# Causal mask of the first attention moved from a mask matmul to a DVE and a POOL operation

## The chip, the cores and the metric

The kernel runs on one core of a Trainium2 chip. Its time is the device time of one execution in microseconds (us); three runs of the kernel before gave 2786.08, 2787.8 and 2792.44 us, median 2787.8 us. The engines are PE (TensorE, matmul), PEld (its weight loads, a row of its own in the trace), DVE (VectorE), ACT (ScalarE), POOL (GpSimd) and SP (which issues most DMAs). They run their own instruction streams and wait for each other by semaphores.

## The reference, cut to what matters

Two transformer blocks on 1024 tokens of width 1024. The change touches only the attention of the first block: 8 heads of width 64, and for query t the keys s < t (strictly causal) get weights by "stick breaking":

```
z = q_i @ k.T / sqrt(64)                       # per head, 128 queries x all keys
mask = k_pos[None, :] < t_pos[:, None]
log_fail = where(mask, log_sigmoid(-z), 0)     # masked keys count as "fail = 1"
suffix = reverse_cumsum(log_fail) - log_fail   # over the keys after s
a = where(mask, exp(log_sigmoid(z) + suffix), 0)
out = a @ v
```

Written without logarithms this is: beta = sigmoid(z), fail = sigmoid(-z), left = the product of fail over all later keys, and weight = beta * left. At masked places fail must be 1 and beta must be 0.

## The kernel before, in words

Attention is worked through in 96 chunks (CHUNKS, L322). A chunk is one head, one block of 128 queries and up to 512 keys. The eight heads form four pairs j; `par` is the head in its pair. For one pair there are 24 chunks: per head, four chunks of the second half of the queries against its own half of keys (widths 128, 256, 384, 512), the same four query blocks against the first half of keys (`before`, all 512 wide, no mask needed), and later four chunks of the first half of the queries (again 128 to 512 wide). So 64 of the 96 chunks hold the diagonal block, always as their last 128 keys, and 32 don't.

The engines share the work of chunk i:

- PE, `score` (L841 to L862): two matmuls (L853 with high parts, L856 with the low part of k) write z to a PSUM bank, and for the 64 diagonal chunks a third one (L860) adds a table of 0 and -1e30 to the last 128 columns. The semaphore event "z" comes with the last of them.
- ACT (L1676, L1680): fail = sigmoid(-z), then beta = sigmoid(z), both into SBUF.
- DVE (L2702): a scan over fail from the last key to the first gives left. For 32 chunks ACT then copies the scan's last column to `carry` (L1695), where the `before` chunk of the same queries starts.
- POOL (L3809): beta = beta * left, in place.
- PE (`turn_weights`, L766): transposes of the weight; ACT (L1689) and DVE (L2713) split the result into a high and a low part, weight_hi and weight_lo; PE (`mix`, L887, L889) multiplies these with v.

The steps are software-pipelined by a written loop: in round i PE does score(i+1), transposes of chunk i-2 and a mix of an older group of four; ACT and DVE do fail, beta and scan of chunk i and weight_hi, weight_lo of chunk i-2. Between them each engine takes pieces of a "filler": the projection of q, k and v for the next pair (`qkv_steps`; L801, L802, L804 on PE), and during the last pair a part of the pooling projection (`pool_steps`; L829, L830, L832). The filler's results come back to the other engines: ACT cuts q and k into high parts (L1616, L1623, L1624), DVE makes the scaled copies and the low parts (L2615 raw, L2622 for q, L2631 for k_low, L2639 v_raw, L2647 v_parts), and PE transposes v_raw (again L766). POOL makes w_lo, the low part of a weight (L3759), first in some rounds, and then the product of chunk i. Each engine does its own list strictly in order.

At the end of the stage DVE adds the last output rows (L2723), and from there begins the pooling part.

Of the kernel before, what the change touches and what calls it, by code (L numbers as in the profile page):

```python
# [9 lines left out]
BF16 = mybir.dt.bfloat16  # L10
ACT = mybir.ActivationFunctionType
ALU = mybir.AluOpType
AX = mybir.AxisListType

P = 128
# [4 lines left out]
HALF = 512  # L20
NH = T // HALF
EPS = 1e-6
NEG = -1e30
# [43 lines left out]
def constants():  # L67

    p, j = np.arange(P)[:, None], np.arange(P)[None, :]
    table = np.zeros((P, N_CONST), np.float32)  # L70

    def put(name, value):
        table[:, CONST[name]:CONST[name] + value.shape[1]] = value

    put("ident", (p == j).astype(np.float32))
    put("ones", np.ones((P, P), np.float32))
    k2 = np.arange(2 * P)[None, :]
    masks = np.where(j >= p, NEG, 0.0).astype(np.float32)
    half = AT_DIM // 2
    rot = np.zeros((P, P), np.float32)  # L80
    for to in range(P):
        d = to % AT_DIM
        rot[to + half if d < half else to - half, to] = -1.0 if d < half else 1.0
    late = np.concatenate([
        rot,
        np.where((k2 > p) & (k2 <= p + P), 0.0, NEG).astype(np.float32),
        np.where(p > j, NEG, 0.0).astype(np.float32),
    ], axis=1)
    counts = np.concatenate([1.0 / np.minimum(np.arange(16) + 1, w) for w in WINDOWS])
    put("inv_count", np.broadcast_to(counts.astype(np.float32), (P, 64)))  # L90
    inv = (np.float32(10000.0) ** (-np.arange(half, dtype=np.float32) / np.float32(half))).astype(np.float32)
    ang = (np.arange(T, dtype=np.float32)[None, :] * inv[:, None]).astype(np.float32).astype(np.float64)
    cos, sin = np.cos(ang).astype(np.float32), np.sin(ang).astype(np.float32)
    rope = np.concatenate([np.tile(cos, (4, 1)), np.tile(sin, (4, 1))], axis=1)
    return table, masks, late, np.ascontiguousarray(rope)
# [226 lines left out]
CHUNKS = mixing_chunks()  # L322
# [25 lines left out]
def two_blocks(nc, io, known=None):  # L348
    with ExitStack() as ctx:
        S = Signals(nc, ctx, known)  # L350
# [11 lines left out]
        def sb(name, shape, dt=F32):  # L362
            return sb_in(ctx, name, shape, dt)
# [2 lines left out]
        consts = sb("consts", [P, N_CONST])  # L366
        vecs = sb("vecs", [P, N_VEC])
        ident_bf = sb("ident_bf", [P, P], BF16)
        causal_bf = sb("causal_bf", [P, P], BF16)
        mod = sb("mod", [P, 6 * KD])  # L370
        gain = sb("gain", [P, 4 * KD])
        final_gain = sb("final_gain", [P, 4, KD])
# [14 lines left out]
        masks = sb_in(first, "masks", [P, P])  # L387
# [6 lines left out]
        q_both = [sb_in(attn, f"q_both{par}", [P, T], F32R) for par in range(2)]  # L394
        k_twice = [sb_in(attn, f"k_twice{par}", [P, T], F32R) for par in range(2)]
        k_low = sb_in(attn, "k_low", [P, T], F32R)
# [4 lines left out]
        beta = [sb_in(attn, f"beta{i}", [P, HALF]) for i in range(4)]  # L401
        fail = [sb_in(attn, f"fail{i}", [P, HALF + 1]) for i in range(2)]
# [175 lines left out]
        def block_of(b):  # L578
            return slice(b * P, (b + 1) * P)
# [92 lines left out]
        def tensor(e):  # L672
            w = Await(S, e)
# [167 lines left out]
            def score(i):  # L841
                j, par, g, before, n, first, blocks = CHUNKS[i]
                z = bank(i % 2)[:, 0:blocks * P]
                if i >= 2:
                    w.wait_ge("beta", i - 2)
                else:
                    w.wait_ge("raw", (0, 1, 0))
                half, keys, rows = first // 4, slice(first * P, (first + blocks) * P), head_rows(par)
                w.wait_ge("q_hi", (j, g, par))
                w.wait_ge("q_lo", (j, g, par))  # L850
                w.wait_ge("k_hi", (j, half, par))
                w.wait_ge("k_twice", (j, half, par))
                e.matmul(z, q_both[par][:, block_of(n)], k_twice[par][:, keys], start=True, stop=False,  # L853
                         skip_group_check=True)
                w.wait_ge("k_lo", (j, half, par))
                made = e.matmul(z, q_both[par][rows, block_of(n)], k_low[rows, keys], start=False, stop=before,  # L856
                                skip_group_check=True)
                if not before:
                    w.wait_ge("mask", "causal")
                    made = e.matmul(z[:, (blocks - 1) * P:], ident_bf[:, :], causal_bf[:, :], start=False, stop=True,  # L860
                                    skip_group_check=True)
                made.then_inc(*S.of("z", i))  # L862

            def turn_weights(i):
                blocks = CHUNKS[i][6]
# [31 lines left out]
            for i in range(len(CHUNKS) + MIX_AFTER + 4):  # L897
                j, step = divmod(i, PER_PAIR)
# [593 lines left out]
            n = take("w_up2")  # L1492
# [1062 lines left out]
        def vector(e):  # L2555
            w = Await(S, e)
# [37 lines left out]
                if k >= 1:  # L2594
                    add_square("a", k, norm_row[:, :], tmp[:, (k - 1) % 2, :])
            w.wait_ge("in_masks", 0)
            e.tensor_copy(causal_bf[:, :], masks[:, :]).then_inc(*S.of("mask", "causal"))
            w.wait_ge("in_const", 0)
            e.tensor_copy(ident_bf[:, :], const("ident")).then_inc(*S.of("mask", "ident"))
            inverse("a", norm_row, tmp[:, 1, :])  # L2600
# [83 lines left out]
            for i in range(len(CHUNKS) + MIX_AFTER + 5):  # L2684
                j, step = divmod(i, PER_PAIR)
                if step == 0 and j < 4:
                    for _ in filler:
                        pass
                    filler = qkv_steps(j + 1) if j < 3 else pool_steps()
                if i < len(CHUNKS):  # L2690
                    before, n, width = CHUNKS[i][3], CHUNKS[i][4], CHUNKS[i][6] * P
                    first = HALF - width
                    w.wait_ge("fail", i)
                    if i >= 3:
                        w.wait_ge("weight", i - 3)
                        if (i - 3) in carried:
                            w.wait_ge("carry", i - 3)
                    if before:
                        w.wait_ge("carry", i - 4)
                    at = first if i in carried else first + 1  # L2700
                    after = fail[i % 2][:, at:HALF + 1][:, ::-1]
                    e.tensor_tensor_scan(left[i % 3][:, at:HALF + 1][:, ::-1], after, after,  # L2702
                                         carry[:, n % 4:n % 4 + 1] if before else 1.0, ALU.mult,
                                         ALU.min).then_inc(*S.of("left", i))
                next(filler, None)
                if 0 <= i - 2 < len(CHUNKS):
                    t = i - 2
                    n, blocks, q = CHUNKS[t][4], CHUNKS[t][6], t // 4
                    hi = weight_hi[q % 2][:, 0:blocks, block_of(n % 4)]
                    w.wait_ge("weight_hi", t)  # L2710
                    if q >= 2:
                        w.wait_ge("mixed", q - 2)
                    e.tensor_tensor(weight_lo[q % 2][:, 0:blocks, block_of(n % 4)],  # L2713
                                    bank(2 + t % 2)[:, 0:blocks * P].rearrange("p (b t) -> p b t", t=P),
                                    hi.bitcast(F32), ALU.subtract).then_inc(*S.of("weight_lo", t))
                q, b = divmod(i - 4 - MIX_AFTER, 4)
                if b == 3 and q >= 0 and (QUADS[q][2] == 0 or QUADS[q][3]):
                    o = sum_of(q)
                    j2, par, g = SUMS[o]
                    rows, cols = head_rows(par), half_of(g)  # L2720
                    y_rows = yb_raw[rows, j2, cols]
                    w.wait_ge("y_part", o)
                    e.tensor_tensor(y_rows, y_rows, bank(4 + o % 2)[rows, :], ALU.add).then_inc(*S.of("y", o))  # L2723
                next(filler, None)
                if j < 3 and step in (16, 17):
                    cut_q(j + 1, 1, step - 16)
                elif j < 3 and step in (18, 19):
                    cut_k(j + 1, 1, step - 18)
                elif j < 4 and step in (0, 1):
                    cut_k(j, 0, step)  # L2730
                elif j < 4 and step in (2, 3):
                    cut_q(j, 0, step - 2)
# [1014 lines left out]
        def gpsimd(e):  # L3747
# [50 lines left out]
            for i in range(len(CHUNKS)):  # L3798
                j, step = divmod(i, PER_PAIR)
                if step == 0 and j < 4:  # L3800
                    for _ in filler:
                        pass
                    filler = qkv_steps(j + 1) if j < 3 else pool_steps()
                next(filler, None)
                width = CHUNKS[i][6] * P
                kept = beta[i % 4][:, 0:width]
                w.wait_ge("left", i)
                w.wait_ge("beta", i)
                e.tensor_tensor(kept, kept, left[i % 3][:, HALF + 1 - width:HALF + 1],  # L3809
                                ALU.mult).then_inc(*S.of("weight", i))  # L3810
                next(filler, None)
# [702 lines left out]
```

## Time and profile before

| | |
|---|---|
| median of 3 runs | 2787.8 us |
| profiled execution, its own time | 2786.96 us |
| span of the profile | 2785.2 us |
| first attention stage, from the start of the profile | about 52 to 333 us |
| PE busy in the span | 2668.6 us (96%) |
| DVE, ACT, POOL busy in the span | 59%, 40%, 39% |
| mask matmuls (L860) | 64, all between 52.4 and 321.5 us |

The busy share of PE counts matmuls whose ends are modelled, so it is an upper view of it; what decides a stage is which wait ends last there. In the first attention PE is close to always busy, but at the borders between two pairs of heads it waits for other engines.

### The profile page before, as it was taken

To read this page: it belongs to the slowest core of one execution; us is meant where nothing else is said; L and a number is where in the kernel's file an instruction comes from. 1 tells how busy PE (TensorE), PEld (TensorE's weight loads), DVE (VectorE), ACT (ScalarE), POOL (GpSimd) and SP (SyncE) were. 2 spreads that over 40 slices of the span, in tenths; PEclk is the share of its full clock that TensorE was granted. 3 is DMA by queue.
4 is the path that set the end of the run, shared out by engine and by line. 5 is a ranking of instruction groups with operands and counts; after the bars stand their busy time and mean duration, and the time that the engine had idled before them with its cause. 6 is when DMAs were issued, how large, how long until landed. Compare 5 with 4: busy or idle time off the path is not lost.

```text
span 2785.2 us, 31774 instructions
## 1 busy us (share of the span) xinstructions
PE 2668.6 (96%) x12096; PEld 2135.2 (77%) x12096; DVE 1634.5 (59%) x1877; ACT 1111.0 (40%) x1888; POOL 1079.3 (39%) x705
## 2 busy tenths in 40 slices
PE   8999989999999999999999999999987999999997
PEld 6666768888778888888877678778756888888885
DVE  6777776652855555555663646527367465565656
ACT  6666521113533333233353433455344433343343
POOL 2444422224444444344444321123445444444445
PEclk9999999999999999999999999999999999999999
DMA  3000034433111111111212111122321111111113
GB/s 120 23 24 24 3 122 154 153 118 114 38 46 61 46 61 61 46 46 61 70 44 101 62 39 38 43 70 72 121 83 32 59 46 46 61 46 61 60 46 136
DMA packets 72055, 185.03 MB, mean 66 GB/s; under 512 B 7384, under 2 KB 20952, under 8 KB 71776
## 3 DMA queue, kind: packets, MB, share of 16 engines
q1 hardware_dynamic: 71904, 183.01, 19.9%
q8 instruction: 96, 1.57, 0.2%
q14 instruction: 55, 0.45, 0.1%
HBM read 167.71 MB, written 15.27 MB: 66 GB/s over the span
## 4 chain that ended last, share of the span: by engine, by line
PE 81%; DVE 9%; issue 3%; ACT 3%; POOL 2%; DMA 1%; SPq 0%; DVEq 0%; POOLq 0%; ACTq 0%
PE psum_mem L998 27%; PE psum_mem L704 17%; PE psum_mem L1038 16%; PE psum_mem L766 2%; PE psum_mem L1190 2%; PE psum_mem L1195 2%; PE psum_mem L1192 2%; PE psum_mem L750 2%; PE psum_mem L801 1%; PE psum_mem L856 1%; PE psum_mem L804 1%; PE psum_mem L802 1%; PE psum_mem L1267 1%; POOL w_lo L3759 1%; PE psum_mem L1232 1%
## 5 line engine op out<-in xcount | busy, mean ns | idle before, releaser
L3851 POOL TENSOR_TENSOR w_lo<-w_raw,w_hi 128x512 fp32r<-128x512 f32 x298 | 434.1, 1463 | 498.1 <-ACT w_hi L1789 497.6
L3759 POOL TENSOR_TENSOR w_lo<-w_raw,w_hi 128x1024 fp32r<-128x1024 f32 (+2 forms) x105 | 236.1, 2249 | 636.5 <-ACT w_hi L1559 591.3
L1789 ACT CAST w_hi<-w_raw 128x512 fp32r<-128x512 f32 x298 | 182.5, 620 | 297.8 <-PE psum_mem L998 115.4
L998 PE MATMUL psum_mem<-h_hi,w_hi 128*128 128x512 f32 x672 | 265.0, 394 | 15.0 <-ACT norm_row L2426 8.5
L998 PE MATMUL psum_mem<-h_hi,w_lo 128*128 128x512 f32 x672 | 264.0, 393 | 0.6 <-POOL w_lo L3851 0.6
L998 PE MATMUL psum_mem<-h_lo,w_hi 128*128 128x512 f32 x672 | 263.8, 393 | 0.0
L704 PE MATMUL psum_mem<-h_hi,w_hi 128*128 128x512 f32 x736 | 234.8, 400 | 14.0 <-ACT h_hi L1593 8.8
L704 PE MATMUL psum_mem<-h_hi,w_lo 128*128 128x512 f32 x736 | 230.0, 394 | 3.5 <-POOL w_lo L3759 3.5
L704 PE MATMUL psum_mem<-h_lo,w_hi 128*128 128x512 f32 x736 | 230.7, 395 | 2.6 <-DVE h_lo L3483 2.2
L1559 ACT CAST w_hi<-w_raw 128x1024 fp32r<-128x1024 f32 (+2 forms) x105 | 100.2, 954 | 270.9 <-PE psum_mem L704 242.5
L704 PEld LDWEIGHTS psum_mem<-h_hi,w_hi 128*128 128x128 f32 x736 | 138.7, 191 | 47.3 <-ACT h_hi L1593 8.8
L704 PEld LDWEIGHTS psum_mem<-h_hi,w_lo 128*128 128x128 f32 x736 | 139.7, 190 | 35.1 <-POOL w_lo L3759 5.6
L704 PEld LDWEIGHTS psum_mem<-h_lo,w_hi 128*128 128x128 f32 x736 | 139.7, 190 | 34.6 <-DVE h_lo L3483 3.4
L2996 DVE TENSOR_TENSOR x_block<-x_block,psum_mem 128x1024 f32<-128x1024 f32 x88 | 107.3, 1219 | 93.8 <-PE psum_mem L1038 93.7
L998 PEld LDWEIGHTS psum_mem<-h_hi,w_hi 128*128 128x128 f32 x672 | 127.6, 190 | 44.3 <-ACT norm_row L2426 9.4
L998 PEld LDWEIGHTS psum_mem<-h_hi,w_lo 128*128 128x128 f32 x672 | 127.5, 190 | 27.9 <-POOL w_lo L3851 1.3
L998 PEld LDWEIGHTS psum_mem<-h_lo,w_hi 128*128 128x128 f32 x672 | 127.5, 190 | 26.8 <-DVE h_lo L2903 0.4
L3809 POOL TENSOR_TENSOR beta<-beta,left 128x128 f32<-128x128 f32 (+2 forms) x96 | 87.6, 914 | 142.5 <-DVE left L2702 141.6
L1190 PE MATMUL psum_mem<-h_hi,w_hi 128*128 128x512 f32 x272 | 113.2, 416 | 4.6 <-POOL state L3970 3.4
L3648 DVE TENSOR_TENSOR y_mem<-y_mem,psum_mem 128x1024 f32<-128x1024 f32 x72 | 87.5, 1216 | 48.1 <-PE psum_mem L1038 47.9
L1195 PE MATMUL psum_mem<-h_hi,w_lo 128*128 128x512 f32 x272 | 107.2, 394 | 0.0
L998 PE MATMUL psum_mem<-form_hi,w_hi 128*128 128x512 f32 x264 | 103.0, 390 | 3.8 <-ACT form_hi L1809 2.1
(457 smaller groups left out, 6333.2 us busy)
## 6 DMA issues: line engine op xcount, KB each, us to landing
w_raw<-in_w_up_b SPq DMA_DIRECT2D x44, 512.0 KB, 3.3
w_raw<-in_w_in_a SPq DMA_DIRECT2D x32, 512.0 KB, 3.4
ada_raw<-in_w_ada SPq DMA_DIRECT2D x64, 256.0 KB, 3.3
w_raw<-in_w_ffn_up SPq DMA_DIRECT2D x22, 512.0 KB, 3.2
w_raw<-in_w_ffn_gate SPq DMA_DIRECT2D x22, 512.0 KB, 3.3
w_raw<-in_w_ffn_down SPq DMA_DIRECT2D x22, 512.0 KB, 3.2
w_raw<-in_w_down_b SPq DMA_DIRECT2D x22, 512.0 KB, 3.3
merged<-in_w_ada SPq DMA_DIRECT2D x32, 256.0 KB, 3.2
```

Of the source, the lines that this page charges most:

```text
L704: made = e.matmul(pairs.half(use, half), wt, x[:, half_of(half)], start=at == 0 and part == 0, stop=at == len(rhs) - 1 and part == 2, skip ...
L998: made = e.matmul(out, wt, x, start=j <= DIFF_3 and k == 0 and part == 0, stop=k == KH - 1 and part == 2, skip_group_check=True)
L1038: made = e.matmul(out[:, half, :], wt, x[:, half_of(half)], start=i == 0 and part == 0, stop=i == FFN_GROUP - 1 and part == 2, skip_group_ ...
L1190: e.matmul(bank(6 + half), high, h_hi[:, k, cols], start=k == 0, stop=False, skip_group_check=True)
L1195: made = e.matmul(bank(6 + half), low, h_hi[:, k, cols], start=False, stop=k == KD - 1, skip_group_check=True)
L1559: e.copy(w_hi[:, i, 0:width], w_raw[:, i, 0:width]).then_inc(*S.of("w_hi", c))
L1789: e.copy(w_slot(w_hi, slot, of), source).then_inc(*S.of("w_hi", key))
L2996: e.tensor_tensor(x1[:, m, :], x1[:, m, :], down_banks(g, m), ALU.add).then_inc(*S.of("x1", (g, m)))
L3648: e.tensor_tensor(y[:, m, :], y[:, m, :], down_banks(g, m), ALU.add).then_inc(*S.of("y_add", (g, m)))
L3759: e.tensor_tensor(w_lo[:, i, 0:width], w_raw[:, i, 0:width], w_hi[:, i, 0:width].bitcast(F32), ALU.subtract).then_inc(*S.of("w_lo", c))
L3809: e.tensor_tensor(kept, kept, left[i % 3][:, HALF + 1 - width:HALF + 1], ALU.mult).then_inc(*S.of("weight", i))
L3851: e.tensor_tensor(w_slot(w_lo, slot, of), source, w_slot(w_hi, slot, of).bitcast(F32), ALU.subtract).then_inc(*S.of("w_lo", key))
```

## The change

The third matmul of `score` is left out, and "z" comes with the second one. The table changes from 0 / -1e30 to 1 where the key is earlier than the query and 0 elsewhere (`earlier_bf`, still 128x128 in bf16). For each of the 64 diagonal chunks DVE, ahead of the scan, replaces the last 128 columns of fail by max(earlier < 0.5, fail), which is 1 at masked places; it then waits for that result and scans. For the same chunks POOL, once beta is there, multiplies the last 128 columns of beta by the table, waits for its own result, and then waits for left as before.

```
-    masks = np.where(j >= p, NEG, 0.0).astype(np.float32)
+    masks = (j < p).astype(np.float32)
@@ score (PE)
-                made = e.matmul(z, q_both[par][rows, block_of(n)], k_low[rows, keys], start=False, stop=before,
-                                skip_group_check=True)
-                if not before:
-                    w.wait_ge("mask", "causal")
-                    made = e.matmul(z[:, (blocks - 1) * P:], ident_bf[:, :], causal_bf[:, :], start=False, stop=True,
-                                    skip_group_check=True)
-                made.then_inc(*S.of("z", i))
+                e.matmul(z, q_both[par][rows, block_of(n)], k_low[rows, keys], start=False, stop=True,
+                         skip_group_check=True).then_inc(*S.of("z", i))
@@ vector: round i, after the waits for fail, the weight of i-3 and the carry
+                    if not before:
+                        own_block = fail[i % 2][:, HALF - P:HALF]
+                        w.own("mask")
+                        e.scalar_tensor_tensor(out=own_block, in0=earlier_bf[:, :], scalar=0.5, in1=own_block,
+                                               op0=ALU.is_lt, op1=ALU.max).then_inc(*S.of("fail_kept", i))
+                        w.own("fail_kept")
@@ gpsimd: round i
+                w.wait_ge("beta", i)
+                if not CHUNKS[i][3]:
+                    own_block = beta[i % 4][:, width - P:width]
+                    w.wait_ge("mask", "causal")
+                    e.tensor_tensor(own_block, own_block, earlier_bf[:, :], ALU.mult).then_inc(*S.of("beta_kept", i))
+                    w.own("beta_kept")
                 w.wait_ge("left", i)
-                w.wait_ge("beta", i)
```

On DVE, before, in the rounds in which v_raw of the next pair is due (the scan of the 512-wide chunk, k_low, and the scan of a 128-wide one):

```order
L2631 TENSOR_TENSOR k_low<-tmp_mem,k_twice 64x512
L2702 SCALAR_TENSOR_TENSOR left<-fail 128x512
L2713 TENSOR_TENSOR weight_lo<-psum_mem,weight_hi 128x2x128
L2631 TENSOR_TENSOR k_low<-tmp_mem,k_twice 64x512
```

And the same place on DVE now (lines have moved by one to five), up to v_raw:

```order
L2626 TENSOR_TENSOR k_low<-tmp_mem,k_twice 64x512
L2699 SCALAR_TENSOR_TENSOR fail<-earlier_bf,fail 128x128
L2703 SCALAR_TENSOR_TENSOR left<-fail 128x512
L2714 TENSOR_TENSOR weight_lo<-psum_mem,weight_hi 128x2x128
L2626 TENSOR_TENSOR k_low<-tmp_mem,k_twice 64x512
L2699 SCALAR_TENSOR_TENSOR fail<-earlier_bf,fail 128x128
L2703 SCALAR_TENSOR_TENSOR left<-fail 128x128
L2634 TENSOR_TENSOR v_raw<-psum_mem,norm_row 128x512
```

Each scan of a diagonal chunk has one more operation directly ahead of it, and all that follows on DVE stands behind it.

On POOL, before, at the border between two pairs, where w_lo of a new weight is made ahead of the products:

```order
L3809 TENSOR_TENSOR beta<-beta,left 128x384
L3809 TENSOR_TENSOR beta<-beta,left 128x512
L3759 TENSOR_TENSOR w_lo<-w_raw,w_hi 128x1024
L3809 TENSOR_TENSOR beta<-beta,left 128x128
L3809 TENSOR_TENSOR beta<-beta,left 128x256
```

The same place on POOL now:

```order
L3815 TENSOR_TENSOR beta<-beta,left 128x384
L3812 TENSOR_TENSOR beta<-beta,earlier_bf 128x128
L3815 TENSOR_TENSOR beta<-beta,left 128x512
L3760 TENSOR_TENSOR w_lo<-w_raw,w_hi 128x1024
L3812 TENSOR_TENSOR beta<-beta,earlier_bf 128x128
L3815 TENSOR_TENSOR beta<-beta,left 128x128
L3812 TENSOR_TENSOR beta<-beta,earlier_bf 128x128
L3815 TENSOR_TENSOR beta<-beta,left 128x256
```

The mask product of a chunk stands between w_lo and the product with left; w_lo itself has not moved.

## Rows read from the trace of the kernel before

**Rows 1.** The page, chain that ended last: share of the span by engine.

```profile
PE 81%; DVE 9%; issue 3%; ACT 3%; POOL 2%; DMA 1%; SPq 0%; DVEq 0%; POOLq 0%; ACTq 0%
```

**Rows 2.** Busy time by stretch: length, PE, PEld, DVE, ACT, POOL, PEclk, DMA, GB/s.

```profile
52.00:333.00 281.00, 271.40 (x1289) 190.90 (x1288) 203.75 (x270) 176.11 (x405) 113.41 (x107) 0.99 0.06 20
...
276.00:280.00 4.00, 3.70 (x11) 1.97 (x10) 3.21 (x6) 2.95 (x8) 1.15 (x2) 0.67 0.00 0
280.00:284.00 4.00, 4.00 (x12) 2.65 (x11) 3.19 (x4) 3.06 (x6) 1.90 (x2) 0.50 0.00 0
```

**Rows 3.** Waits, 52 to 333 us: us in total, times, longest.

```profile
POOL beta L3809 <- DVE left L2702: 141.6, 80, 3.0
...
DVE weight_lo L2713 <- ACT weight_hi L1689: 46.2, 56, 1.6
...
ACT carry L1695 <- DVE left L2702: 10.0, 12, 1.9
...
PEld psum_mem L766 <- DVE v_raw L2639: 8.5, 6, 1.6
PEld psum_mem L853 <- ACT beta L1680: 7.4, 13, 1.5
```

**Rows 4.** Timeline of PE: a score with mask, a score without.

```profile
152.27 0.50 PE L856 MATMUL psum_mem<-k_low,q_both 64*128 64x512 f32 x1
...
152.70 0.23 PE L860 MATMUL psum_mem<-causal_bf,ident_bf 128*128 128x128 bf16 x1
...
153.06 0.39 PE L802 MATMUL psum_mem<-h_lo,w_hi 128*128 128x512 f32 x1
...
155.11 0.49 PE L856 MATMUL psum_mem<-k_low,q_both 64*128 64x512 f32 x1
...
155.87 0.40 PE L802 MATMUL psum_mem<-h_lo,w_hi 128*128 128x512 f32 x1
```

**Rows 5.** Groups by shape, 52 to 333 us: busy us, mean ns, idle before.

```profile
L860 PE MATMUL psum_mem<-causal_bf,ident_bf 128*128 128x128 bf16 x64 | 14.7, 230 | 0.0
...
L2702 DVE TENSOR_TENSOR_SCAN left<-fail 128x128 f32<-128x128 f32 x8 | 5.1, 634 | 0.1
...
L2713 DVE TENSOR_TENSOR weight_lo<-psum_mem,weight_hi 128x128 fp32r<-128x128 f32 x16 | 4.4, 278 | 5.3 <-ACT weight_hi L1689 5.3
```

**Rows 6.** Timeline of DVE and POOL, 316 to 319 us: start, us.

```profile
316.90 1.09 POOL L3809 TENSOR_TENSOR beta<-beta,left 128x512 f32<-128x512 f32 x1 [1.16 <-DVE left L2702]
...
317.06 1.21 DVE L2702 TENSOR_TENSOR_SCAN left<-fail 128x128 f32<-128x128 f32 x1
...
318.35 0.41 POOL L3809 TENSOR_TENSOR beta<-beta,left 128x128 f32<-128x128 f32 x1 [0.36 <-DVE left L2702]
```

**Rows 7.** Chain of waits, 107 to 112 us: start, us, what.

```profile
107.27 1.22 DVE left L2702
...
108.84 0.69 DVE k_low L2631
...
110.25 0.42 DVE left L2702
110.67 0.59 DVE v_raw L2639
...
111.31 0.66 PE psum_mem L766 x4
```

**Rows 8.** Chain of waits, 126 to 132 us.

```profile
128.21 0.91 DVE left L2702
129.12 0.02 issue
129.14 0.03 ACT carry L1695
...
131.43 0.51 PE psum_mem L853
```

**Rows 9.** Chain of waits, 320 to 327 us.

```profile
320.02 0.44 PE psum_mem L766 x4
...
324.26 1.24 DVE left L2702
...
325.57 1.10 POOL beta L3809
```

More of the change, by code:

```diff
@@ L368, in two_blocks @@
         ident_bf = sb("ident_bf", [P, P], BF16)
-        causal_bf = sb("causal_bf", [P, P], BF16)
+        earlier_bf = sb("earlier_bf", [P, P], BF16)
         mod = sb("mod", [P, 6 * KD])
@@ L2596, in vector @@
             w.wait_ge("in_masks", 0)
-            e.tensor_copy(causal_bf[:, :], masks[:, :]).then_inc(*S.of("mask", "causal"))
+            e.tensor_copy(earlier_bf[:, :], masks[:, :]).then_inc(*S.of("mask", "causal"))
             w.wait_ge("in_const", 0)
```

## The prediction

> **What bounds the kernel now.** I read the chain of waits by engine first: PE carries 81% of it, DVE 9%, ACT 3% [rows 1]. So an instruction taken from PE is worth its time only where PE has no gap, and one given to DVE costs only where DVE stands on the chain. The reader should then look at the first attention alone, 52 to 333 us: PE is busy for 271.40 of 281 us, DVE for 203.75, POOL for 113.41 [rows 2]. PE has some 9.6 us of gaps there. The view of waits says where they come from: the transposes of v wait 8.5 us for v_raw in 6 places, and the scores wait 7.4 us for beta in 13 places [rows 3]. Elsewhere the other engines wait: POOL for the scan (141.6 us), DVE for weight_hi (46.2 us). No row of that view has fail waiting for the scores, so a z that is ready sooner speeds nothing up.
>
> The chain in order of time then shows which gaps hang on DVE. There are three kinds of passages:
> - A, before v_raw, at 107, 179 and 251 us: the 512-wide scan, k_low, a 128-wide scan, v_raw, and PE starts behind it [rows 7]. Both scans are of diagonal chunks.
> - B, at the start of each pair, at 57, 128, 200 and 272 us: the scan, then carry on ACT, then the cuts of k, fail and beta, and PE's score waits for beta [rows 8]. ACT's waits for the scan at carry, 10.0 us in 12 places, are these [rows 3]. The scans of two rounds (256 and 384 wide) stand in this loop, both masked.
> - C, the last chunk: scan, product on POOL, PE [rows 9]. One passage.
>
> **What leaves PE.** 64 matmuls of L860, which the page of groups prices at 14.7 us, 230 ns each [rows 5]. That is not what they hold up. From the start of L856 to the start of the second filler matmul L802 it takes 153.06 - 152.27 = 0.79 us with the mask and 155.87 - 155.11 = 0.76 us without, for the same 512 keys [rows 4]: 0.03 us. The next matmul streams while the end of L860, which is modelled, is still drawn. 64 x 0.03 = 1.9 us. The ends of this term: 0, if all lies in a gap, and 64 x 0.05 = 3.2 us for the narrow chunks, whose own price without mask no row shows.
>
> **What DVE gets.** 64 operations on 128x128. No row shows this form. The nearest is weight_lo on 128x128, 278 ns [rows 5]; the upper end is the 128x128 scan, 634 ns in the mean. I take 0.28 us and 0.03 us for the hand-over to the scan that waits for it (such hand-overs are 0.02 us in [rows 8]): 0.31 us, in all 20 us of DVE time. Where DVE waits for weight_hi, and PE has weights in stock, it is hidden: the chunk of which the product ends on POOL at 317.99 is transposed at 320.02 [rows 6, 9], 2 us of stock. In A two masks are not hidden, as DVE goes from scan to scan without a wait; in B two; in C one. 3 x 0.62 + 4 x 0.62 + 0.31 = 4.7 us.
>
> **What POOL gets.** 64 products on 128x128, the same form as the 0.41 us product at 318.35 [rows 6]. POOL waits 141.6 us for the scan anyway, and beta is there before left, so on POOL's own account this is hidden by the scan. It is not hidden from DVE. At 317.06 a 128x128 scan takes 1.21 us while POOL multiplies from 316.90 to 317.99, and at 110.25 the same scan takes 0.42 us [rows 6, 7]: it stood until POOL was done. Before, POOL was idle during the scan of the same chunk, because it waited for it. Now its mask product becomes ready just then, and either it goes first and the scan stands for 0.41 us, or the scan does and the product comes 0.41 us later. In A, B and C, I count one such product on the way to PE: 8 x 0.41 = 3.3 us. Lower end 0 (always in an idle piece of DVE), upper end three products in each of A and B (the chunk before, and the two of the passage), 7 x 3 x 0.41 = 8.6 us.
>
> The Trainium skill, "SBUF — State Buffer", section "SBUF: two separate sides", states this as a rule: a DVE operation with two SBUF inputs and a GpSimd operation take an exclusive lock on a shared pair of ports for the whole instruction, and the other blocks. By that rule the trace agrees (1.21 against 0.42 us), and the DVE mask, which has two SBUF inputs, would be caught as well as the scan; this is what speaks against putting both halves of the mask on these two engines.
>
> **The sum.** -1.9 + 4.7 + 3.3 = +6.1 us. On the profiled execution, 2786.96 us, that is 2793.1 us; its time lies 0.8 us below the median of 2787.8, against which I forecast 2793.9 us. From the stage to the end it passes on in full: the first DVE operation of the pooling part starts behind the last attention rows, and no transfer is near its limit (20 GB/s in the stage [rows 2]).
>
> **Rivals.**
> 1. The locks don't meet and DVE's masks half hide. For it: DVE waits 46.2 us for weight_hi, and only the passages count. Then -1.9 + 4.7 = +2.8 us, or 0 if B has a little slack (4 x 0.62 = 2.5 us less): 2788 to 2791 us. This is the case on the other side, not measurably slower. It decides as soon as fewer than about half of the POOL products fall on a scan.
> 2. The locks always meet: -1.9 + 4.7 + 8.6 = +11.4 us. To this comes the last stretch, 309 to 318 us, in which DVE has hardly a pause: five masks of 0.31 + 0.41 us are 3.6 us, against 2.0 us of stock, 1.6 us more. +13 us, 2801 us. For it: B stands just behind w_lo on POOL, when mask products and products queue up. Against it: in A and B DVE has short waits that take up a part.
> 3. TensorE's clock. At the fourth border, after PE had stood for beta, the granted clock is 0.67 in 276 to 280 us and 0.50 in 280 to 284 us, which is the 1.2 GHz level for some (0.33 + 0.5) x 4 / 0.5 = 6.6 us, and costs half of that, 3.3 us, if PE is the bound [rows 2]. With 1 us more of gap at the second and third border the clock could fall there too: +6.1 and one or two times 3.3, 2797 to 2801 us. Against it: there the filler has twice the matmuls.
> 4. The change pays: all masks hide, -1.9 to -3.2 us, and the low clock at the fourth border goes, -3.3 us: 2781 to 2783 us. Against it: every passage on the chain has a scan of a diagonal chunk in it, which can only get longer.
>
> **How the numbers follow.** What one measurement can tell from no change is about 0.2%, 5.6 us. Forecast 0.42 (own range 2791 to 2797.5 us), rival 1 0.28, rival 2 0.16, rival 3 0.08, rival 4 0.06. The forecast lies at the edge of 0.2%: I give 0.26 of its 0.42 to slower. Slower: 0.26 + 0.16 + 0.08 = 0.50. Faster: of rival 4 0.04. Same: 0.46. The range 2788 to 2803 us takes in rivals 1 to 3 and leaves out rival 4 and the far ends of 2.
>
> **What would show it.** After the change the groups should show 64 DVE operations of about 0.28 us (more in the mean, if the lock bites) and 64 POOL products of 0.41 us or more; PE from L856 to the second filler matmul 0.76 us in all chunks; PE's waits for v_raw and for beta grown from 8.5 and 7.4 us by together about 8 us; the stage, now 52 to 333 us, ending some 6 us later. Scans beside a mask product should be longer by up to 0.41 us. The forecast is wrong if those two waits don't grow (rival 1 or 4), if PE waits for the product on POOL in steady rounds (rival 2), or if a stretch at half clock appears that was not there (rival 3). A DVE mask of over 0.5 us would be wrong in the size, not in the place.

## The result, and the profile after

The changed kernel takes 2802.11 us in the median (2799.19 to 2804.02, 4 runs) against 2786.94 us of the kernel before (4 runs): ratio 1.005, 95% interval 1.0033 to 1.0067, so 15 us or 0.5% slower. That is inside the range on record (2788 to 2803), on the side that was forecast, and 8 us above the forecast of 2793.9. It is also outside the forecast's own range (2791 to 2797.5) and next to the numbers of rival 2 (2801) and rival 3 (2797 to 2801): the range on record holds it because it was drawn around the rivals as well.

The profiled execution took 2804.02 us with a span of 2802.2 us. Its waits from 52 to 349 us, which is the stage of before and what it has grown by (engine, line, waited for, us in total, times, longest); they answer to [rows 3]:

```profile
POOL beta L3815 <- DVE left L2703: 83.0, 61, 2.7
...
DVE weight_lo L2714 <- ACT weight_hi L1684: 28.6, 35, 2.7
...
ACT carry L1690 <- DVE left L2703: 18.0, 17, 2.1
PEld psum_mem L766 <- DVE v_raw L2634: 12.4, 6, 3.0
...
PEld psum_mem L853 <- ACT beta L1675: 11.4, 14, 1.5
```

The reader sees both waits of PE grown by about 4 us each (8.5 to 12.4, and 7.4 to 11.4), as the prediction wanted them, and ACT's wait for the scan at carry by 8 us. DVE's wait for weight_hi went from 46.2 to 28.6 us, which fits that most of the 64 masks (27.1 us in all, below) filled time in which DVE stood anyway.

The new operations in the groups by shape of the same stretch (busy us, mean ns, idle before):

```profile
L2699 DVE SCALAR_TENSOR_TENSOR fail<-earlier_bf,fail 128x128 f32<-128x128 bf16 x64 | 27.1, 424 | 4.1 <-ACT fail L1671 3.4
...
L3812 POOL TENSOR_TENSOR beta<-beta,earlier_bf 128x128 f32<-128x128 f32 x64 | 46.0, 719 | 30.2 <-ACT beta L1675 30.0
```

In the mean they are 424 and 719 ns, where the forecast had 280 and 410; the shortest are 274 and 425 ns. Where two such operations overlap in the timeline they are the long ones, as the next passage shows. On PE, the score of a 512-wide diagonal chunk, to hold against [rows 4]:

```profile
157.79 0.50 PE L856 MATMUL psum_mem<-k_low,q_both 64*128 64x512 f32 x1
...
158.56 0.39 PE L802 MATMUL psum_mem<-h_lo,w_hi 128*128 128x512 f32 x1
```

0.77 us, where it was 0.79 with the mask matmul.

**Passage A, opened.** DVE and POOL before the first v_raw of a border (start, us), and PE behind it:

```profile
108.02 1.36 POOL L3815 TENSOR_TENSOR beta<-beta,left 128x384 f32<-128x384 f32 x1 [1.29 <-DVE left L2703]
...
112.10 0.88 POOL L3812 TENSOR_TENSOR beta<-beta,earlier_bf 128x128 f32<-128x128 f32 x1
```

```profile
108.84 0.69 DVE L2699 SCALAR_TENSOR_TENSOR fail<-earlier_bf,fail 128x128 f32<-128x128 bf16 x1 [0.19 <-ACT fail L1671]
109.56 1.34 DVE L2703 TENSOR_TENSOR_SCAN left<-fail 128x512 f32<-128x512 f32 x1
...
111.25 1.44 DVE L2626 TENSOR_TENSOR k_low<-tmp_mem,k_twice 64x512 fp32r<-64x512 f32 x1
112.72 0.40 DVE L2699 SCALAR_TENSOR_TENSOR fail<-earlier_bf,fail 128x128 f32<-128x128 bf16 x1
113.16 0.42 DVE L2703 TENSOR_TENSOR_SCAN left<-fail 128x128 f32<-128x128 f32 x1
113.50 0.67 DVE L2634 TENSOR_TENSOR v_raw<-psum_mem,norm_row 128x512 f32<-128x512 f32 x1
```

```profile
114.22 1.12 PE L766 MATMUL psum_mem<-consts,v_raw 128*128 128x128 f32 x4 [2.52 <-DVE v_raw L2634]
```

The first mask takes 0.69 us, since POOL's product of the chunk before (which was there already) runs until 109.38; the second takes 0.40 beside POOL's mask product. From mask to scan that is 0.72 and 0.44 us. The scan between them takes 1.34 us (1.22 in [rows 7]) and k_low 1.44 us. [rows 7] has 0.69 us for k_low, but a chain shows only a piece of an operation; in the timeline of the kernel before k_low took 1.37 us:

```profile
108.84 1.37 DVE L2631 TENSOR_TENSOR k_low<-tmp_mem,k_twice 64x512 fp32r<-64x512 f32 x1
```

So the passage grew by 0.72 + 0.44 us of masks, and by 0.12 us at the scan and 0.06 us at k_low, 1.34 us in all. PE waits 2.52 us, where it was 1.17. The row of PE shows a second thing: four small matmuls take 1.12 us, in [rows 7] they took 0.66. PE runs at half clock for a part of these stretches (stretch, length, PE, PEld, DVE, ACT, POOL, granted clock):

```profile
112.00:116.00 4.00, 1.78 (x7) 1.59 (x8) 2.56 (x5) 0.63 (x3) 1.38 (x3) 0.74 0.00 0
116.00:120.00 4.00, 4.00 (x17) 2.61 (x15) 2.37 (x5) 1.69 (x6) 1.06 (x2) 0.83 0.00 0
...
264.00:268.00 4.00, 3.29 (x10) 2.22 (x10) 2.54 (x7) 1.21 (x4) 0.83 (x2) 0.51 0.00 0
268.00:272.00 4.00, 4.00 (x14) 3.08 (x13) 1.32 (x3) 1.36 (x3) 0.69 (x2) 0.63 0.00 0
```

**Passage B, opened.** The chain of waits at the second border (start, us), to hold against [rows 8]:

```profile
132.46 0.52 DVE fail L2699
...
133.01 0.87 DVE left L2703
...
135.79 0.30 DVE fail L2699
...
136.12 0.97 DVE left L2703
...
139.37 0.30 DVE fail L2699
...
139.70 1.44 DVE left L2703
```

There are three masks on it, not two. The third scan takes 1.44 us; in the run with DVE's mask alone (run 1 below) it takes 1.24, without POOL's mask product beside it.

**Where the time went, by place.** For each of the 96 chunks I took the start of its k_low matmul (L856) in both timelines; the difference is how far behind the kernel is. It stays level, or falls by 0.01 to 0.05 us a round, for most rounds, and steps up at few places. In us, each column one stretch of rounds (pair and round), "end" from there to the first matmul behind the stage. The last column is how much later that matmul starts, counted from the start of the profile. It also holds how much later the first k_low matmul starts, which has nothing to do with the masks: from -0.4 (no mask) to +1.2 us (DVE's mask alone), 0.2 us for the changed kernel.

| kernel | B1 1.0-7 | A1 1.21-23 | B2 2.3-7 | A2 2.21-23 | B3 3.3-7 | A3 3.21-23 | B4 4.3-7 | end | behind the stage |
|---|---|---|---|---|---|---|---|---|---|
| changed | 1.49 | 2.73 | 1.36 | 1.29 | 1.32 | 4.10 | 0.10 | 1.87 | 14.0 |
| DVE's mask alone | 0.97 | 2.15 | 0.96 | 2.15 | 1.01 | 2.14 | -0.51 | 0.46 | 10.0 |
| POOL's mask alone | 0.24 | 0.42 | -0.02 | 0.46 | 0.04 | 1.98 | -1.46 | 0.65 | 2.4 |
| no mask | -0.01 | -0.02 | -0.03 | -0.01 | -0.03 | -0.04 | -1.48 | -0.17 | -2.5 |
| PE kept busy (sized) | 1.49 | 1.31 | 1.35 | 1.33 | 1.37 | 1.30 | -0.12 | 2.13 | 9.9 |
| DVE's mask on 16 columns | 0.64 | 1.93 | 0.60 | 0.40 | 0.62 | 0.40 | -0.85 | 0.22 | 4.2 |
| difference form | -0.71 | -0.06 | -0.74 | -0.05 | -0.72 | -0.07 | -0.26 | -0.47 | -2.8 |
| difference form, DVE's mask | 0.37 | 0.57 | 0.28 | 0.56 | 0.31 | 0.58 | -0.74 | 0.74 | 2.7 |
| POOL's mask last | 1.34 | 4.00 | 1.19 | 2.66 | 1.20 | 2.64 | -0.30 | 1.43 | 13.3 |

Each row is one profiled execution, and the clock differs from one to the next. Those of "no mask", "difference form, DVE's mask" and "POOL's mask alone" are 5.8, 4.2 and 2.5 us under the median of their kernels.

Of the 17.0 us between the two spans, 3.0 us lie behind the stage, where the code is the same; the profiled execution is 1.9 us above the median of its kernel.

### The profile page after: what moved, and what is told of

Same layout as the page of the kernel before. It is cut to its first block, busy times and chain, and to the rows that moved or that the text cites. A ratio compares the mean times of both kernels' runs of the same rounds, so it can differ in the third digit from the quotient of the medians.

```text
span 2802.2 us, 31775 instructions
## 1 busy us (share of the span) xinstructions
PE 2673.7 (95%) x12032; PEld 2137.9 (76%) x12032; DVE 1663.3 (59%) x1941; ACT 1112.1 (40%) x1888; POOL 1123.6 (40%) x769
## 4 chain that ended last, share of the span: by engine, by line
PE 80%; DVE 9%; issue 3%; ACT 3%; POOL 2%; DMA 1%; SPq 0%; DVEq 0%; POOLq 0%; ACTq 0%
PE psum_mem L993 27%; PE psum_mem L704 17%; PE psum_mem L1033 15%; PE psum_mem L1185 2%; PE psum_mem L1190 2%; PE psum_mem L1187 2%; PE psum_mem L766 2%; PE psum_mem L750 2%; PE psum_mem L801 1%; PE psum_mem L856 1%; PE psum_mem L1262 1%; PE psum_mem L802 1%; PE psum_mem L804 1%; POOL w_lo L3760 1%; PE psum_mem L1227 1%
## 5 line engine op out<-in xcount | busy, mean ns | idle before, releaser
L993 PE MATMUL psum_mem<-h_lo,w_hi 128*128 128x512 f32 x672 | 263.0, 391 | 1.3 <-DVE h_lo L2904 1.3
L704 PE MATMUL psum_mem<-h_lo,w_hi 128*128 128x512 f32 x736 | 230.9, 395 | 3.0 <-DVE h_lo L3484 2.7
L993 PEld LDWEIGHTS psum_mem<-h_lo,w_hi 128*128 128x128 f32 x672 | 127.0, 189 | 28.6 <-DVE h_lo L2904 2.1
L1187 PE MATMUL psum_mem<-h_lo,w_hi 128*128 128x512 f32 x272 | 107.1, 394 | 0.0
```

The source lines that it names most:

```text
L704: made = e.matmul(pairs.half(use, half), wt, x[:, half_of(half)], start=at == 0 and part == 0, stop=at == len(rhs) - 1 and part == 2, skip ...
L993: made = e.matmul(out, wt, x, start=j <= DIFF_3 and k == 0 and part == 0, stop=k == KH - 1 and part == 2, skip_group_check=True)
L1187: e.matmul(bank(6 + half), high, h_lo[:, k, cols], start=False, stop=False, skip_group_check=True)
```

## Experiments

All with the changed kernel's code as the base, or the one before where it is said. Ratios are to the kernel before, run on the same chip; x 2787.8 us gives microseconds.

**1. DVE's mask alone**

```
-                    own_block = beta[i % 4][:, width - P:width]
-                    e.tensor_tensor(own_block, own_block, earlier_bf[:, :], ALU.mult)...
```

> The changed kernel with POOL's mask product left out (beta is not masked, so masked keys keep a weight). PE's mask matmul is gone, DVE's 64 masks stay. Theory 1 (the two masks lock each other out): DVE alone costs its 0.31 us in each passage without a product in its way, about -2 + 5 = +3 us against before (2 to 6), far from the +15 of the whole change, and DVE's mask falls from 424 ns in the mean to about 300. Theory 2 (DVE's own added work is the cost, POOL's is hidden as it waits anyway): about +13 to +15, nearly the whole.

Measured: 1.0035 (1.0022 to 1.0047), +10 us. Neither +3 nor +15. Its masks are 293 ns in the median, against 401 in the changed kernel, but 392 ns in the mean, where about 300 was expected: some still stand beside other operations of POOL. Without POOL's mask products two thirds of the loss are still there.

Not all of that is DVE's own time. A costs 2.15 us at each of its three places, and there is half clock behind each of them. Run 8 has the same two masks in A and full clock behind them, and A costs 0.57 + 0.06 = 0.63 us there against run 7. The first stretches behind A1, in run 1 and then in run 8:

```profile
112.00:116.00 4.00, 2.16 (x10) 1.35 (x9) 2.97 (x8) 1.36 (x5) 0.41 (x1) 0.88 0.00 0
116.00:120.00 4.00, 4.00 (x15) 2.82 (x14) 1.62 (x5) 1.28 (x3) 0.64 (x1) 0.69 0.01 2
```

```profile
112.00:116.00 4.00, 2.93 (x15) 2.19 (x16) 3.00 (x7) 0.94 (x3) 0.40 (x1) 1.00 0.00 0
```

So some 1.5 us of the 2.15 are clock, three times in this profile.

**2. POOL's mask alone**

```
-                        e.scalar_tensor_tensor(out=own_block, in0=earlier_bf[:, :], scalar=0.5, in1=own_block, ...)
```

> The changed kernel with DVE's mask left out (fail is not masked, so the scan takes in masked keys). POOL's 64 mask products stay. Theory 1: the products still stand against scan and k_low, about -2 + 5 = +3 us (1 to 7). Theory 2: POOL's product is hidden by its wait for left, -2 to 0 us. If the two parts are each about +3 and together +15, the rest is their meeting and the clock.

Measured: 1.001 (1.0001 to 1.0019), +3 us. In the table it costs 0.4 us at A1 and A2, and 1.98 us at A3, where there is half clock behind it (granted clock 0.65 in 256 to 260 us); at B2 and B3 nothing.

**3. No mask**

```
-                        e.scalar_tensor_tensor(out=own_block, in0=earlier_bf[:, :], scalar=0.5, in1=own_block, ...)
-                    e.tensor_tensor(own_block, own_block, earlier_bf[:, :], ALU.mult)...
```

> No causal mask in the first attention at all (neither matmul nor DVE nor POOL operation). It measures what the mask matmul holds up on PE: by 0.03 us each -1.9 us against before; by its 230 ns in the list of groups it would be -14.7 us. Both theories expect -1 to -3 us.

Measured: 0.9993 (0.9984 to 1.0002), -2 us, which can't be told from none. In the timeline the stage ends 2.5 us sooner, of which 1.5 us are at B4, where its clock doesn't fall, as it does in [rows 2]:

```profile
276.00:280.00 4.00, 3.31 (x17) 2.12 (x15) 3.24 (x5) 3.10 (x8) 1.29 (x2) 1.00 0.00 0
280.00:284.00 4.00, 3.35 (x16) 2.06 (x15) 3.97 (x5) 3.02 (x7) 1.09 (x1) 1.00 0.00 0
```

From "no mask" DVE's mask adds 0.0042, 11.7 us, and POOL's 0.0017, 4.7 us; with both, -2.0 + 11.7 + 4.7 = +14.4 against the +14 to +15 measured. Each of these steps is known to 3 or 4 us only, so the parts add up within that. Theory 1, that mostly their meeting costs, falls; theory 2, that POOL's costs nothing, falls too. By place their meeting is not nothing: at B2 and B3 the two alone cost 0.94 and 1.05 us together, and in the changed kernel it is 1.36 and 1.32.

**4. PE kept busy before v_raw, 26 small matmuls**

```
+                else:
+                    w.wait_ge(*(("v_lo", (j, 0, 1)) if half else ("raw", (j, 1, 1))))
+                    keep_clock(bank(7 - half), 26)
                 w.wait_ge("v_raw", (j, half))
```

> The changed kernel, and PE runs 26 small matmuls on a free bank ahead of each wait for v_raw of the later pairs, so that it is busy while it waits (3 borders, 2 halves each). Theory 3: of the +15 us some 4 to 5 are TensorE's clock, which fell behind the passages at the first and third border; then those two stretches at half clock are gone and the time is 3 to 5 us below the changed kernel (2802.1), about 2798. Rival: the small matmuls themselves hold up PE where v_raw is already there, and nothing is gained, or up to 3 us are lost; the waits for v_raw remain about as long in both.

Measured: 1.0127 (1.0113 to 1.0141), +35 us. The number of matmuls was wrong. Here they are at the first of six places, each of the 26 as two records:

```profile
111.62 5.96 PE L689 MATMUL psum_mem<-consts 128*128 128x128 f32 x52
```

5.96 us beside a wait of 2.5 and, at the other three places, of 0.8. It settled nothing on the time and gave the price, 0.23 us each, for run 9.

**5. A memset on POOL in the product's place**

```
-                    e.tensor_tensor(own_block, own_block, earlier_bf[:, :], ALU.mult)...
+                    e.memset(mod[:, :], 0.0)...
```

> The changed kernel with POOL's mask product replaced by a memset of a small unused tile (128x48), so POOL has an instruction in the same place, behind the same wait for beta, that reads no SBUF (beta is not masked). Theory 1 in the form that reading is what locks DVE out: the time is that of the kernel with DVE's mask alone, within 1.5 us, and DVE's masks and scans are not stretched beside the memset. Rival (any POOL instruction there holds DVE up, or the extra step in POOL's list is the cost): 3 or more us above it.

Measured: 1.0037 (1.0025 to 1.005), +10 us, the same as DVE's mask alone (1.0035). One more step in POOL's list costs nothing. It fits that only an operation that reads SBUF holds DVE up, but a memset of 48 columns is also shorter than the product, so that is not shown by this run alone.

**6. POOL's mask behind the product with left**

```
                     e.tensor_tensor(kept, kept, left..., ALU.mult).then_inc(*S.of("product", i))
+                    w.own("product")
+                    e.tensor_tensor(own_block, own_block, earlier_bf[:, :], ALU.mult).then_inc(*S.of("weight", i))
```

> The changed kernel with POOL's mask product behind the product with left instead of ahead of it (same 64 products, output unchanged). Then POOL is idle while DVE masks and scans the same chunk, as before. Theory 1: masks and scans are shorter than in the changed kernel, but the 0.4 us now fall on k_low and on the next chunk; 3 to 7 us better than the changed kernel, 2795 to 2799. Rival (the count of POOL operations is what costs, wherever they stand): within 2 us of the changed kernel.

Measured: 1.0055 (1.0043 to 1.0068), +15 us, the same as the changed kernel. In time the place of the product on POOL makes no difference, and the rival held. DVE's masks are no shorter (429 ns in the mean). The profiles add a reservation: each of the first three B costs 0.12 to 0.17 us less than in the changed kernel, and the clock fell behind all three A and not behind two, so this run doesn't show that the place is worth nothing once the clock is left out.

**7. Weight as a difference, beta left out (base: the kernel before)**

```
-                    e.activation(beta[i % 4][:, 0:width], z, ACT.Sigmoid, bias=0.0, scale=1.0)...
-                e.tensor_tensor(kept, kept, left[i % 3][:, HALF + 1 - width:HALF + 1], ALU.mult)
+                e.tensor_tensor(kept, left[i % 3][:, HALF + 1 - width:HALF + 1], left[i % 3][:, HALF - width:HALF], ALU.subtract)
```

> The kernel before with its mask matmul, but beta is never computed: the weight is left[s+1] - left[s], which is beta times left since beta = 1 - fail. ACT loses 96 sigmoids, the scores wait for fail instead of beta, the scan has one column more in 64 chunks, POOL has one subtraction per chunk, and the output is the same up to rounding. If ACT's part of the loop at the borders counts (fail, beta, PE's score), each of 4 borders gets 0.4 to 0.9 us back: -2 to -4 us against before, perhaps a low clock stretch less (-3 us). Rival: the loop is bounded by DVE and POOL, 0 us.

Measured: 0.9988 (0.9979 to 0.9996), -3 us, and by the table -0.7 us at each of the first three borders B. So beta is a part of that loop: the score waits for fail alone. A doesn't move.

**8. The same with the mask on DVE alone and no mask matmul**

```
+                        e.scalar_tensor_tensor(out=own_block, in0=earlier_bf[:, :], scalar=0.5, in1=own_block, ...)
-                    made = e.matmul(z[:, (blocks - 1) * P:], ident_bf[:, :], causal_bf[:, :], ...)
```

> The difference form with the mask on DVE alone (no mask matmul; a masked key has fail = 1, so left[s+1] - left[s] is 0 there and POOL needs no mask). Theory 1: as the kernel with DVE's mask alone, less what beta's absence gives: between -2 and +2 us against before, some 15 us under the changed kernel. Rival: DVE's masks are the cost wherever they are, +8 us or more against before.

Measured: 1.0017 (1.0008 to 1.0026), +5 us: 8 us more than run 7, and between the two expectations (at most +2, at least +8). It is 11 us under the changed kernel and not 15. Against run 7 its masks cost 0.63 us at each A, two steps, and 1.02 to 1.08 us at each of the first three B, three steps, all at full clock. The mask on PE is the cheaper one here too.

**9. PE kept busy, 10 and 3 small matmuls**

```
+                    keep_clock(bank(7 - half), (10, 3)[half])
```

> The changed kernel with 10 small matmuls ahead of the first wait for v_raw at each of three borders and 3 ahead of the second (they took 0.23 us each in the run with 26, so 2.3 and 0.7 us beside waits of 2.5 and 0.8). If the clock is part of the +15 (theory 3), the half-clock stretches behind the first and third of these passages go, the passages cost 1.3 us each instead of 2.5 to 4.1, and the time is 3 to 5 us under the changed kernel: +10 to +12 against before. Rival: nothing is gained, +15.

Measured: 1.0037 (1.0025 to 1.0049), +10 us. By the medians it is 10.4 us over its kernel before, where the changed kernel is 15.2 over its own, but the intervals of the two ratios overlap; the trace is clearer. Its stretches, to hold against those of the changed kernel above:

```profile
112.00:116.00 4.00, 3.70 (x26) 2.94 (x25) 2.97 (x7) 1.12 (x4) 1.35 (x3) 1.00 0.00 0
116.00:120.00 4.00, 4.00 (x20) 2.84 (x19) 3.34 (x6) 1.45 (x4) 1.50 (x3) 1.00 0.00 0
...
264.00:268.00 4.00, 4.00 (x20) 2.71 (x18) 2.59 (x6) 2.54 (x7) 1.07 (x2) 1.00 0.00 0
268.00:272.00 4.00, 4.00 (x19) 2.95 (x19) 3.14 (x6) 1.97 (x5) 1.74 (x3) 1.00 0.00 0
```

Behind all three A the granted clock is 1.00, the 2.4 GHz level (at B4 it still falls, to 0.59 in 284 to 288 us), and the passages A cost 1.31, 1.33 and 1.30 us instead of 2.73, 1.29 and 4.10. So 1.4 + 2.8 = 4.2 us of the changed kernel's loss are half clock behind a wait, in the one execution that each profile shows. In the table 4.1 us are gone behind the stage, nearly all of it at A1 and A3. Theory 3 holds.

**10. DVE's mask twice (base: run 1)**

```
                         w.own("fail_kept")
+                        e.scalar_tensor_tensor(out=own_block, in0=earlier_bf[:, :], scalar=0.5, in1=own_block, ...)
+                        w.own("fail_again")
```

> The kernel with DVE's mask alone, with the mask operation done twice in a row (64 more operations of 0.33 us from start to start; beta is not masked). If each passage waits for DVE's added time (theory 2), every mask on a passage costs once more: 3 passages x 2 masks + 4 x 3 + 1, 19 x 0.33 = +6.3 us over the kernel with one, more if the clock falls once more (up to +3 each). Rival (a threshold: the first mask broke something, the second is free): 0 to +2 us. Two masks per passage in B, as the prediction counted: 15 x 0.33 = +5.0.

Measured: 1.0087 (1.0074 to 1.01), 14.5 us over run 1 where 6 were expected. At the second and third border B it is 1.99 and 2.00 us against 0.96 and 1.01: one more us each, three masks of 0.33 us. The rest of the miss is in A (4.41 and 4.43 us at A2 and A3 against 2.15 and 2.14, where the second pair of masks is 0.66 and the rest goes with longer half clock, granted 0.63 and 0.51 in 192 to 200 us), at the end (3.4 against 0.5), and at B1 (3.38 against 0.97). At B1 1.9 us come in a single round, which in run 1 costs nothing. The first scan of the stage starts 0.02 us behind POOL's w_lo and stands for it:

```profile
54.86 2.64 DVE L2706 TENSOR_TENSOR_SCAN left<-fail 128x129 f32<-128x129 f32 x1
```

```profile
54.84 2.38 POOL L3763 TENSOR_TENSOR w_lo<-w_raw,w_hi 128x1024 fp32r<-128x1024 f32 x1 [9.11 <-ACT w_hi L1554]
```

In run 1 this scan begins 0.3 us ahead of w_lo and takes 0.43 us. One more mask ahead of it made it late.

**11. DVE's mask on 16 columns (base: run 1)**

```
-                        own_block = fail[i % 2][:, HALF - P:HALF]
+                        own_block = fail[i % 2][:, HALF - 16:HALF]
```

> The kernel with DVE's mask alone, with the mask on 16 of its 128 columns (the rest of the diagonal block and beta are not masked). If the time of the operation counts, 112 columns less are about 0.12 us less of 0.33: the passages give back 19 x 0.12 = 2.3 us, and if A's wait falls under what holds the clock, up to 4 us more: 2 to 6 us under the kernel with DVE's mask alone. Rival: the cost is the fixed part (issue and hand-over by semaphore) and the result is within 1 us of it.

Measured: 1.0016 (1.0007 to 1.0024), 5.3 us under run 1. Its chain at the second border:

```profile
131.25 0.39 DVE fail L2699
131.66 0.70 DVE left L2703
134.28 0.19 DVE fail L2699
134.50 0.97 DVE left L2703
137.75 0.19 DVE fail L2699
137.96 1.24 DVE left L2703
```

From mask to scan it is now 0.21 us (134.28 + 0.19, and the hand-over). The first of the three takes 0.41, but the scan behind it is as much shorter (0.70 against 0.91 us in [rows 8]). B costs 0.60 to 0.64 us = 3 x 0.21, A 0.40 = 2 x 0.20 where the clock held. With 128 columns B cost 0.96 to 1.01 = 3 x 0.33. So where the clock holds, DVE's part of the cost is the count of masks on the loop times their time from start to start. It is not all of this run's time: at A1 the clock fell in spite of the shorter mask (granted 0.82 and 0.76 in 112 to 120 us), and A1 costs 1.93 us.

**12. Run 7 with PE kept busy at the last border**

```
+                elif j == 3 and half == 1:
+                    w.wait_ge("v_lo", (3, 0, 1))
+                    keep_clock(bank(6), 3)
+                if j == 3 and step == 3:
+                    w.wait_ge("v_lo", (3, 1, 1))
+                    keep_clock(bank(7), 4)
```

> The difference form of the kernel before (mask matmul kept, no beta), with 4 small matmuls of PE ahead of one score of the last pair and 3 ahead of its last wait for v_raw, where PE waits anyway (0.8 us each). If the half-clock stretch at the fourth border is from those waits, it goes: -1.5 us against the difference form, -4 us against before. Rival: it stays, and the small matmuls cost up to 0.5 us.

Measured: 0.9985 (0.9976 to 0.9993), -4 us; against run 7 it can't be told apart by time. In the trace the half clock of [rows 2] at 276 to 284 us is gone, B4 is 1.7 us shorter than before and 1.5 shorter than in run 7:

```profile
276.00:280.00 4.00, 3.21 (x12) 1.89 (x12) 3.36 (x5) 2.63 (x7) 1.04 (x1) 1.00 0.00 0
280.00:284.00 4.00, 4.00 (x22) 2.99 (x21) 4.00 (x5) 1.41 (x3) 2.08 (x2) 1.00 0.00 0
```

The profile of run 12 also has half clock at the start of the stage (granted 0.71 in 52 to 56 us), which run 7 has not; B1 is 1.1 us longer there, which takes back most of the gain.

Runs 7 and 12 are faster than both kernels of the case, by 0.1% against the one before.

## Why the prediction was right or wrong, point by point

- **What bounds the kernel, and where.** Right for the places. PE has its gaps at the borders of the pairs and at the end, the masks cost there, and elsewhere the stock hides them: between A1 and B2, for example, the changed kernel doesn't fall behind at all.
- **What leaves PE.** The kind was right, the size too large. 0.79 to 0.77 us a chunk and not 0.76, and without any mask the stage is 2.5 us shorter, of which 1.5 are the clock at B4 and 0.4 the start of the stage; the matmuls themselves hold up some 0.7 us (0.01 us each), not 1.9. The list of groups with its 14.7 us would have misled by a factor of twenty.
- **DVE's mask, 0.31 us.** The step of 0.31 to 0.33 us is right (runs 10, 11). In B the step that failed is the count: the third round's mask is on the loop as well, 3 x 0.33 = 1.0 us and not 0.62, as run 1 shows by itself (0.96 to 1.01 us).
- **POOL's product on the way.** Forecast was one lock of 0.41 us in each passage. In A it is 1.31 - 0.63 = 0.7 us (1.31 against 1.03 us for the passage): the largest piece is that the first mask takes 0.69 and not 0.29 us, and it meets a product that was there before the change, which I had not seen: POOL's product with left of the chunk before. In the first three B the product adds 0.3 to 0.5 us to DVE's mask, near the 0.41. That the engines stand for each other is read off the durations; that it is a reading of SBUF which does it is the rule of the Trainium skill, "SBUF — State Buffer", section "SBUF: two separate sides", with which these durations agree and which run 5 doesn't settle.
- **A and B together.** Forecast 3.1 and 4.1 us, measured 3 x 1.31 = 3.9 us for A without the clock, and 1.49 + 1.36 + 1.32 + 0.10 = 4.3 us for B. That 4.3 lies so near 4.1 is luck. At the first three B it is 1.3 to 1.5 us against 1.03, the third mask. At B4 it is 0.10 only because the kernel before already pays for half clock there: run 3, at full clock, is 1.48 us ahead of it. The changed kernel has half clock at B4 too,

```profile
288.00:292.00 4.00, 3.90 (x9) 2.63 (x10) 3.19 (x7) 2.92 (x8) 2.38 (x3) 0.50 0.00 0
292.00:296.00 4.00, 4.00 (x13) 2.26 (x12) 3.39 (x4) 2.58 (x7) 1.09 (x1) 0.65 0.00 0
```

and against run 3 it pays 1.58 us there: about what a B costs elsewhere, with little on top for the clock. Why its half clock costs so little beside the waits is not shown.
- **The end, C.** Forecast 0.7, measured 1.9 us. The rows of DVE in the last pair show why:

```profile
321.75 0.88 DVE L2699 SCALAR_TENSOR_TENSOR fail<-earlier_bf,fail 128x128 f32<-128x128 bf16 x1
322.66 2.55 DVE L2703 TENSOR_TENSOR_SCAN left<-fail 128x128 f32<-128x128 f32 x1
```

```profile
322.56 2.38 POOL L3760 TENSOR_TENSOR w_lo<-w_raw,w_hi 128x1024 fp32r<-128x1024 f32 x1
```

```profile
327.55 0.50 PE L884 MATMUL psum_mem<-weight_lo,v_parts 128*128 128x512 f32 x1 [1.00 <-DVE weight_lo L2714]
```

The mask (0.88 us, beside POOL) makes the scan 0.1 us late for w_lo, the scan stands for the whole of w_lo, and PE waits 1.0 us for the weight_lo behind it. Before, the scan of this chunk was done when w_lo began. No run moves w_lo by itself, so this is read off the rows; the first round of run 10 shows the same meeting at another place. This is the last stretch that rival 2 named, with another way there.
- **The clock.** The step that failed by most. The sum had 0 for it and rival 3 had a chance of 0.08. Measured 4.2 us, at A1 (1.4) and A3 (2.8), by run 9. Rival 3 priced a stretch of half clock at 3.3 us if PE is the bound; in [rows 2], for which that was worked out, it is 1.48 us by run 3, where at full clock PE has gaps (3.31 and 3.35 of 4 us busy). A wait that grows by 1.3 us brought half clock behind it at A1 and A3 and not at A2, in this profile; in run 1 it came at all three. I had named B as the place; it was A, where PE stands longest at one stretch. By the prediction's own sign, a stretch at half clock that was not there before, its forecast is wrong and rival 3's mechanism is there.
- **The sum.** By place 3.9 + 4.3 + 1.9 + 4.2 (clock) - 0.3 (all else) = 14.0 us of the stage. The forecast was right in direction and in where the masks cost on DVE and POOL. Against these 14.0 us the forecast was low by 8: 4.2 for the clock at A, 1.2 for the end and 0.8 for A without the clock are steps that failed, and the remaining 1.8 us are 0.2 at B and 1.6 because the matmuls gave less than 1.9 us (with all else, 0.3). Without the clock at A the stage would be +9.8 us (run 9 has +9.9) against +6.1. That the two waits of PE grew by just the 8 us that the prediction named, while the stage grew by 14 and not 6, is luck as well.

Open: what decides if the clock falls at a passage A (it fell at two, at three, at one or at none of them, by run); and 3.0 us of the two spans behind the stage.

## What to carry to other kernels

Price an operation by what starts next, with it and without it, not by its busy time: here a matmul of 230 ns held PE up for 0.01 to 0.02 us, and a DVE operation of 0.28 us cost 0.33 us each time it lay on a loop. Count the operations on the loop over all its rounds, not only those in the piece of the chain that is shown. Where TensorE already waits at some place, as here for 1.17 us before v_raw, look first at what would lengthen this wait: 1.3 us more of it cost another 1.4 and 2.8 us in clock at two of three places. Small matmuls beside the wait, sized to it, kept the clock in run 9; too many of them cost 35 us in run 4. Look also for what a late operation will meet: a scan that came 0.1 us late stood for 2.4 us.

## What the runs showed of the hardware that was not expected

- Half clock behind a wait of PE of 2.5 us: four transposes took 1.12 us instead of 0.66 (granted clock 0.74 and 0.83), and with PE busy in that wait (run 9) it was 1.00. At A2, behind a wait of 2.48 us, the clock did not fall.
- A small fp32 matmul of 128 columns takes 0.23 us and stands in the trace as two records: 26 of them are 52 records and 5.96 us.
- A 128-wide scan on DVE took 2.55 us beside a 2.38 us operation of POOL, six times its own 0.42 us. In run 10 it was 2.64 us for one of 129 columns, which started 0.02 us behind POOL's operation.
